# Sums of weight blocks made by adding transfers of GpSimd, and chunk 4's evacuation placed earlier

**Profiler page.** The page is one execution under the profiler, slowest core; times in us unless marked ns, Lnnn a source line. Parts: engine busy times, 40 slices in busy tenths (PEclk is TensorE's granted clock), DMA queues, the critical chain, the costliest instruction groups (busy, mean ns, idle before and its releaser), DMA issues.

```text
span 495.0 us, 6523 instructions
## 1 busy us (share of the span) xinstructions
PE 485.4 (98%) x2502; PEld 402.9 (81%) x2502; DVE 355.2 (72%) x561; ACT 262.0 (53%) x374; POOL 64.2 (13%) x66
## 2 busy tenths in 40 slices
PE   9999999999999999999999999999999999999993
PEld 8887787777778888888888888888888888888882
DVE  5888855932699958776587887765887667888643
ACT  5885353632656525645445455664675664366422
POOL 2340100100102202000020200000322240040120
PEclk9999999999999999999999999999999999999998
DMA  8989894577576452534535724448248679543304
GB/s 291 330 290 383 298 326 153 187 263 251 133 238 220 150 182 94 171 108 148 171 120 178 255 51 164 131 149 315 85 135 304 245 266 359 163 145 114 141 0 169
DMA packets 56783, 97.50 MB, mean 197 GB/s; under 512 B 4560, under 2 KB 15408, under 8 KB 56368
## 3 DMA queue, kind: packets, MB, share of 16 engines
q1 hardware_dynamic: 54544, 96.03, 57.0%
q10 hardware_dynamic: 2208, 1.06, 0.9%
HBM read 93.93 MB, written 2.10 MB: 194 GB/s over the span
## 4 chain that ended last, share of the span: by engine, by line
PE 94%; issue 2%; DVE 1%; ACT 1%; ACTq 0%; POOL 0%; POOLq 0%; DVEq 0%
PE proj L692 25%; PE proj L694 25%; PE proj L693 25%; PE b_o L988 4%; PE b_t L673 2%; PE b_p L957 2%; PE b_s L858 2%; PE proj L725 2%; PE proj L731 1%; PE proj L736 1%; PE proj L1008 1%; PE b_s L694 1%; PE b_s L692 1%; PE b_s L693 1%; PE b_p L673 0%
## 5 line engine op out<-in xcount | busy, mean ns | idle before, releaser
L1417 DVE TENSOR_TENSOR w_lo<-w_raw,w_hi 128x2048 fp32r<-128x2048 f32 x65 | 150.7, 2322 | 63.9 <-ACT w_hi L1068 63.8
L692 PE MATMUL proj<-w_hi,xT_hi 128*128 128x512 f32 x490 | 193.0, 394 | 0.0
L694 PE MATMUL proj<-w_hi,xT_lo 128*128 128x512 f32 x490 | 191.1, 390 | 0.0
L693 PE MATMUL proj<-w_lo,xT_hi 128*128 128x512 f32 x490 | 190.9, 389 | 0.0
L1068 ACT ACTIVATE w_hi<-w_raw 128x2048 fp32r<-128x2048 f32 x65 | 124.1, 1913 | 31.3 <-PE proj L694 20.4
L692 PEld LDWEIGHTS proj<-w_hi,xT_hi 128*128 128x128 f32 x490 | 92.0, 188 | 20.3 <-issue 1.6
L694 PEld LDWEIGHTS proj<-w_hi,xT_lo 128*128 128x128 f32 x490 | 92.0, 188 | 19.7
L693 PEld LDWEIGHTS proj<-w_lo,xT_hi 128*128 128x128 f32 x490 | 92.1, 188 | 18.1
L1219 ACT ACTIVATE pT<-b_p 128x512 f32<-128x512 f32 (+2 forms) x24 | 11.8, 490 | 51.2 <-PE b_p L957 51.2
L640 POOL TENSOR_TENSOR rope_a<-rope_a,rope_b 128x512 f32<-128x512 f32 (+1 forms) x12 | 15.0, 1275 | 165.5 <-DVE rope_b L1504 165.5
L1698 DVE TENSOR_TENSOR w_lo<-blk_b,w_hi 128x1024 fp32r<-128x1024 f32 x16 | 19.8, 1236 | 18.3 <-ACT w_hi L1134 18.3
(11 more groups left out here) (261 smaller groups left out, 561.9 us busy)
## 6 DMA issues: line engine op xcount, KB each, us to landing
w_raw<-in_w_in_dram SPq DMA_DIRECT2D x51, 1024.0 KB, 5.2
w_raw<-in_w_out_dram SPq DMA_DIRECT2D x14, 1024.0 KB, 5.1
xo<-in_w_ck_dram SPq DMA_DIRECT2D x4, 1024.0 KB, 8.3
xo<-in_w_cv_dram SPq DMA_DIRECT2D x4, 1024.0 KB, 7.2
w_raw<-in_w_in_dram SPq DMA_DIRECT2D x12, 256.0 KB, 6.4
Q<-in_x_dram SPq DMA_DIRECT2D x1, 2048.0 KB, 9.9
out_dram<-Q SPq DMA_DIRECT2D x8, 256.0 KB, 2.8
xo<-in_x_dram SPq DMA_DIRECT2D x3, 512.0 KB, 7.4
```

The costliest lines, as they stand in the source:

```text
L692: nc.tensor.matmul(dst, a_hi, b_hi, start=first, stop=False, skip_group_check=goes_on)
L693: nc.tensor.matmul(dst, a_hi, b_lo, start=False, stop=False, skip_group_check=goes_on)
L694: return nc.tensor.matmul(dst, a_lo, b_hi, start=False, stop=last, skip_group_check=goes_on)
L1417: nc.vector.tensor_tensor(wl, w_raw[:, u % RAW], wh.bitcast(F32), ALU.subtract).then_inc(lo_ready, 1)
```

**Timings so far.**

| what | value |
|---|---|
| median time of 3 runs | 496.91 us |
| profiled execution: its time, its span | 496.85 us, 495.0 us |
| TensorE matmuls busy | 485.4 us (98%) |
| VectorE busy | 355.2 us (72%) |
| ScalarE busy | 262.0 us (53%) |
| GpSimd busy | 64.2 us (13%) |
| chain that ended last: TensorE's share | 94% |
| granted TensorE clock, mean | 0.996 |
| DMA moved | 97.50 MB, mean 197 GB/s |
| waits of TensorE that the waits view lists | 2, each 1.0 us: one before its first matmul, one for `raw_e` of line 1645 |

**Computes.**

```python
h = rmsnorm(x, g_norm)
proj = jnp.einsum('bsd,de->bse', h, w_in)          # [256, 2048] x [2048, 7704]
...                                                # two kinds of attention, gates, norms
y = jnp.concatenate([y_moba, y_nsa], axis=-1)
out = rmsnorm(x + jnp.einsum('bse,ed->bsd', y, w_out), g_final)
```

**Modification.** The weight sums T1 to T4 of all pairs are no longer made by VectorE. GpSimd issues a transfer that reads a block from memory and adds it to a tile (`accum_op=ALU.add`). T1, T2 and T4 grow in one tile `blk_t`: B11 is loaded there, then B12, B22 and B21 are added, each after the sum before has been rounded. T3 is B22, loaded a second time into `blk_a`, plus B12. As these transfers only add, the signs move to the sums of x and of y and to the copies of middle results. Chunk 4's evacuation (`nq_sums(4)`, slot 19) moves up on VectorE ahead of that slot's rounding residual `lo`.

```diff
-        blk_b11 = sb("blk_b11", [P, 2, CW])[:, :, :]
+        blk_a = sb("blk_a", [P, 2, CW])[:, :, :]
...
         def block_raw(p, n):
-            return (blk_b11, blk_b11, blk_b11, blk_b22, blk_b22, blk_b21[p], blk_b11)[n]
+            return (blk_a, blk_t[p], blk_t[p], blk_b22, blk_a, blk_b21[p], blk_t[p])[n]
...
             def block(p, n):
+                if n == 4:
+                    sp.wait_ge(blk_lo, 7 * p + 1)
+                sp.dma_start((blk_a, blk_t[p], blk_b22, blk_b21[p], blk_a)[n],
+                             weight_block(p, ("B11", "B11", "B22", "B21", "B22")[n])).then_inc(blk_in[n], 16)
...
                 if u == 42:
                     sp.wait_ge(xs_lo_ok, 2)
                     block(Z1, 2)
+                    block(Z1, 4)
                 if u == 48:
                     sp.wait_ge(blk_lo, 7 * Z2)
-                    for n in range(4):
+                    for n in (1, 0, 2, 3):
                         block(Z2, n)
+                if u == 50:
+                    block(Z2, 4)
...
+            def t1(p):
+                pool.wait_ge(blk_in[1], 16 * (p + 1))
+                pool.dma_start(blk_t[p], weight_block(p, "B12"), accum_op=ALU.add).then_inc(blk_sum["T1"], 16)
+
+            def t2(p):
+                pool.wait_ge(blk_lo, 7 * p + 2)
+                pool.dma_start(blk_t[p], weight_block(p, "B22"), accum_op=ALU.add).then_inc(blk_sum["T2"], 16)
+
+            def t3(p):
+                pool.wait_ge(blk_in[4], 16 * (p + 1))
+                pool.dma_start(blk_a, weight_block(p, "B12"), accum_op=ALU.add).then_inc(blk_sum["T3"], 16)
+
+            def t4(p):
+                pool.wait_ge(blk_lo, 7 * p + 3)
+                pool.dma_start(blk_t[p], weight_block(p, "B21"), accum_op=ALU.add).then_inc(blk_sum["T4"], 16)
+
             for i, kind in enumerate(KINDS[:NC]):
+                if i == 1:
+                    t1(NQ_PAIR)
+                if i == 2:
+                    t2(NQ_PAIR)
+                    t3(NQ_PAIR)
+                    t4(NQ_PAIR)
+                if i == PAIRS[Z1][0]:
+                    t1(Z1)
+                    t2(Z1)
+                    t3(Z1)
+                    t4(Z1)
+                    t1(Z2)
+                if i == PAIRS[Z1][1]:
+                    t2(Z2)
+                    t3(Z2)
+                    t4(Z2)
...
+            t1(OUT_PAIR)
+            t2(OUT_PAIR)
+            t3(OUT_PAIR)
             pool.wait_ge(gfin_in, 16)
             for c in range(3):
+                if c == 1:
+                    t4(OUT_PAIR)
...
-                    act.wait_ge(blk_sum, 4 * p + {1: 1, 2: 2, 4: 3, 6: 4}[n])
+                    act.wait_ge(blk_sum[{1: "T1", 2: "T2", 4: "T3", 6: "T4"}[n]], 16 * (p + 1))
...
-                step(nc.vector.tensor_tensor(d, c, d, ALU.add), 2)
-                step(nc.vector.tensor_tensor(c, a, c, ALU.subtract), 3)
+                step(nc.vector.tensor_tensor(d, d, c, ALU.subtract), 2)
+                step(nc.vector.tensor_tensor(c, a, c, ALU.add), 3)
...
-            def t1(p):
-                dve.wait_ge(blk_in[1], 16 * (p + 1))
-                nc.vector.tensor_tensor(blk_b11, blk_b12[p], blk_b11, ALU.subtract).then_inc(blk_sum, 1)
...
                     if slot == FIRST_BLOCKS[p]:
                         block_lo(p, 0)
-                        t1(p)
                         block_lo(p, 1)
...
+                if slot == UPC * PAIRS[NQ_PAIR][1] + UPC - 1:
+                    nq_sums(PAIRS[NQ_PAIR][1])
                 if slot > 1 and rounded_at(slot) is not None and rounded_at(slot) < NU:
                     lo(rounded_at(slot))
...
-                if slot % UPC == UPC - 1 and slot < NPROJ and KINDS[slot // UPC] == "nq":
-                    nq_sums(slot // UPC)
+                if slot == UPC * PAIRS[NQ_PAIR][0] + UPC - 1:
+                    nq_sums(PAIRS[NQ_PAIR][0])
```

More of the change, by code:

```diff
@@ L60 @@
 X_PAIRS = PAIRS[:OUT_PAIR]
-FIRST_BLOCKS, T2_SLOT, EARLY = [8, 40, 48, 65], [10, 41, 49, 66], [10, 42, 50, 66]
+FIRST_BLOCKS, EARLY = [8, 40, 48, 65], [10, 42, 50, 66]
 MIDDLE_BLOCKS, LATE_BLOCKS = [11, 42, 50, 67], [11, 43, 51, 68]
@@ L347, in build_layer @@
         kcT, vpad = sb("kcT", [P, TP]), wv[:, CW:2 * CW].rearrange("p (h d) -> p h d", h=HPC)
-        blk_b11 = sb("blk_b11", [P, 2, CW])[:, :, :]
+        blk_a = sb("blk_a", [P, 2, CW])[:, :, :]
         q_blocks = [Q[:, 4 * i:4 * i + 4, :].rearrange("p a t -> p (a t)").rearrange("p (k c) -> p k c", k=2) for i in range(2)]
-        blk_b12 = [q_blocks[0]] + [nv[:, :, :, :].rearrange("p a m c -> p (a m c)").rearrange("p (k c) -> p k c", k=2)] * 3
+        blk_t = [q_blocks[0]] + [nv[:, :, :, :].rearrange("p a m c -> p (a m c)").rearrange("p (k c) -> p k c", k=2)] * 3
         blk_b21 = [q_blocks[1]] + [wv[:, :].rearrange("p (k c) -> p k c", k=2)] * 3
@@ L408, in build_layer @@
         t_out = sem("t_out")
-        blk_in = [sem(f"blk_in{i}") for i in range(4)]
+        blk_in = [sem(f"blk_in{i}") for i in range(5)]
         xs_step, xs_ok, xs_hi_ok, xs_lo_ok = sem("xs_step"), sem("xs_ok"), sem("xs_hi_ok"), sem("xs_lo_ok")
-        blk_hi, blk_lo, blk_sum = sem("blk_hi"), sem("blk_lo"), sem("blk_sum")
+        blk_hi, blk_lo = sem("blk_hi"), sem("blk_lo")
+        blk_sum = {name: sem(f"blk_{name}") for name in ("T1", "T2", "T3", "T4")}
         mid_added = sem("mid_added")
@@ L467, in block_raw, with weight_block @@
         def block_raw(p, n):
-            return (blk_b11, blk_b11, blk_b11, blk_b22, blk_b22, blk_b21[p], blk_b11)[n]
+            return (blk_a, blk_t[p], blk_t[p], blk_b22, blk_a, blk_b21[p], blk_t[p])[n]
+        def weight_block(p, name):
+            c, k0 = PAIRS[p][name[2] == "1"], 2 * (name[1] == "2")
+            w, col = (w_in, CHUNKS[c][1]) if c < NC else (w_out, (c - NC) * CW)
+            return w[0, k0 * P:(k0 + 2) * P, col:col + CW].rearrange("(k p) c -> p k c", p=P)
         def mid_bank(p, i):
@@ L538, in _ @@
                     block(NQ_PAIR, 2)
+                    block(NQ_PAIR, 4)
                 if u == 40:
@@ L560, in _ @@
                     block(OUT_PAIR, 2)
+                    block(OUT_PAIR, 4)
                 if u == RAW:
@@ L1152, in mid_out_ @@
                 m = (0, 1, 0, 1)[i]
-                nc.scalar.activation(mid_copy(p, i), mid_bank(p, i)[:, :], ACT.Copy, scale=rstd[:, m:m + 1]).then_inc(mid_out, 1)
+                scale = (nrstd if i else rstd)[:, m:m + 1]
+                nc.scalar.activation(mid_copy(p, i), mid_bank(p, i)[:, :], ACT.Copy, scale=scale).then_inc(mid_out, 1)
             def silu(i):
@@ L1652, in mid_add @@
                 a = acc[:, m, c * CW:(c + 1) * CW]
-                nc.vector.tensor_tensor(a, mid_copy(OUT_PAIR, i), a, ALU.add).then_inc(mid_added, 1)
+                nc.vector.tensor_tensor(a, a, mid_copy(OUT_PAIR, i), ALU.subtract if i else ALU.add).then_inc(mid_added, 1)
             def y_sums():
@@ L1664, in y_sums @@
                 step(nc.vector.tensor_tensor(ys, ymT_hi[:, 0:UK, :].bitcast(F32), ymT_lo[:, 0:UK, :].bitcast(F32), ALU.add), 9)
-                step(nc.vector.tensor_tensor(d, c, d, ALU.add), 10)
-                step(nc.vector.tensor_tensor(c, a, c, ALU.subtract), 11)
+                step(nc.vector.tensor_tensor(d, d, c, ALU.subtract), 10)
+                step(nc.vector.tensor_tensor(c, a, c, ALU.add), 11)
                 step(nc.vector.tensor_tensor(a, d, a, ALU.subtract), 12)
-                nc.vector.tensor_tensor(b, b, a, ALU.subtract).then_inc(xs_ok, 1)
+                nc.vector.tensor_tensor(b, b, a, ALU.add).then_inc(xs_ok, 1)
             def ys_residual():
@@ L1822, in _ @@
                         block_lo(p, 3)
-                        t3(p)
-                        if p in (NQ_PAIR, OUT_PAIR):
-                            t4(p)
                     if slot == LATE[p]:
@@ L1837, in _ @@
                     block_lo(Z1, 3)
[L1838 to L1842, removed]
                 if slot == 60:
@@ L1882, in _ @@
                         block_lo(p, 5)
-                if slot % UPC == UPC - 1 and slot < NPROJ and KINDS[slot // UPC] == "nq":
-                    nq_sums(slot // UPC)
+                if slot == UPC * PAIRS[NQ_PAIR][0] + UPC - 1:
+                    nq_sums(PAIRS[NQ_PAIR][0])
                 if slot % UPC == UPC - 1 and slot < NPROJ and KINDS[slot // UPC] == "z":
                     scaled(slot // UPC)
-                    if slot // UPC == PAIRS[Z1][1]:
-                        t4(Z2)
                 if slot in CK_SUM_SLOT:
```

**Forecast.** The prediction took TensorE, busy 485.4 of 495.0 us, to bound the kernel: 496.9 - 0.7 (evacuation) + 1.1 (Z1 stall, other pairs, extra reads) = 497.3 us, range 495.7 to 501.2; chances: faster 0.2, same 0.4, slower 0.4.

**After the run.** Run time went up by 2.1%.

The changed kernel took 507.01 us, the median of 4 runs (506.71 to 507.86), against 496.84 us of the kernel before beside it; the ratio is 1.0208, 95% interval 1.0195 to 1.022: the loss is clear, and whether it passes 2% is not. The profiled execution has a span of 505.3 us instead of 495.0.

What follows compares the result with a forecast made beforehand.

Steps and rivals of the forecast that it cites:

- TensorE bounds the kernel, so there is little to win: Whole kernel: TensorE is busy 485.4 of 495.0 us with unchanged work and after the start waits once, 0.96 us.
- 0.7 us back from the evacuation, not 1.0: Chunk 4's evacuation ahead of the rounding: 0.7 us won, as the q residual, needed by the next scores, ends no earlier.
- T1 of Z1 comes 3.7 us later, which stalls TensorE 0.8 to 1.5 us: Pair Z1: T1 lands near 291.5, not rounded at 287.78; ScalarE's order delays the next unit's residual, stalling 0.8 to 1.5 us.
- The weight residual that the prediction named: Pair Z1, next unit's residual: ended at 295.2, read at 298.12, a slack of 2.9 us against T1's 3.7 us delay.
- The other pairs start their sums earlier or have later readers; 0.2 us: Pairs other than Z1: earlier sums or later readers, so 0.2 us for them and the extra reads from memory.
- Adding transfers land in 10 us rather than 7 and hold up Z1 and Z2 alike, about 502 us: Strongest slower case: ScalarE's order costs 3 us more at Z1, nearly as much at Z2; no separate chance given.

**Why the prediction was wrong, and where it was right.**

**The main cause.** The loss of 10 us is all in pair Z2, one of the four pairs of chunks whose weight sums T1 to T4 are now made by adding transfers: with Z2's sums alone put back on VectorE the changed kernel took 496.80 us, and the kernel before 496.89 us beside it. In Z2 a sum is a chain of transfers in a row, each placed only after the one before has landed or been rounded: the load of block B11 (331.76), T1 (issued 338.00, rounded 347.32), T2 (issued 354.60, rounded 362.90); and beside it the second load of block B22 (353.94), T3 (issued 360.86, rounded 367.75). VectorE had T2 ready at 353.70 and T3 at 358.33. TensorE's next product reads T2, whose residual was ready at 365.22, and a copy of a middle result, which stands behind T2 on ScalarE and was ready at 366.06. TensorE waited 6.8 us, nearly all of it for T2 itself, came back at half its clock (2.4 to 1.2 GHz) for twelve matmuls, 2.6 us more, and never made it up. Two changes of order, alone and together, show that there are two such chains:

| Z2's T2 earlier (ahead of GpSimd's product, B11 one unit earlier) | B22's second load one unit earlier | time |
|---|---|---|
| no | no | 507.01 us |
| yes | no | 506.42 us |
| no | yes | 506.13 us |
| yes | yes | 497.22 us |

The kernel before took 496.84 to 496.90 us beside these. Against it, T3 late alone (second line) costs 9.5 us, T2 late alone (third line) 9.2 us, and both late 10.2 us: the two losses lie in the same stretch and do not add up.

**"TensorE bounds the kernel, so there is little to win": right.** After its start TensorE waited once in the kernel before, 0.96 us, for VectorE's evacuation of chunk 4, its copy of a finished result. With only chunk 4's evacuation moved the kernel took 495.90 us, 1.0 us less than before. The 20.6 us of work that VectorE lost were worth 0.2 us at most up to pair Z1: there TensorE led by 1.25 us in the changed kernel and by 1.03 us with the move alone. In the kernel before it waited for none of the sums.

**"0.7 us back from the evacuation, not 1.0": too small by 0.3 us.** The prediction kept the weight's rounding residual, which now runs behind the evacuation, at 3.38 us and let the next scores wait for it. In its new place the residual no longer ran beside GpSimd's product and took 2.28 us, and the scores did not wait.

**"T1 of Z1 comes 3.7 us later, which stalls TensorE 0.8 to 1.5 us": right in size, in part by luck.** T1 of pair Z1 was issued at 283.00 and rounded at 289.90, 6.9 us later, where 7 was the estimate; against TensorE's work it came 3.4 us later. TensorE waited 0.9 us in the changed kernel, and 1.2 and 1.3 us in variants without Z2's loss. The order on ScalarE did it, as predicted, but by another reader: TensorE waited for the keys' residual, made from a tile rounded behind T1. The weight residual that the prediction named was ready 0.9 us before it was read.

**"The other pairs start their sums earlier or have later readers; 0.2 us": this step failed.** It was said for three pairs without their rows. For pairs NQ and OUT it held: no wait of TensorE is listed there. For Z2 the term was 10.4 us. The prediction priced one transfer per T, as at Z1, and took Z2's readers to be later. But TensorE had no other work than the product with T2 from 359.3 on, and T2 was rounded at 362.90. At Z2 the load under T1 was placed only at 331.76, as SyncE had it behind a unit's load that waits for VectorE; T2 must wait for T1 to be rounded, and then stood behind a product of 4.59 us in GpSimd's order (ready to go at 349.64, issued at 354.60); and T3 needs a load of its own, behind a unit that waits for VectorE. The prediction counted the transfers' times and not the order of the queues that place them.

**"Adding transfers land in 10 us rather than 7 and hold up Z1 and Z2 alike, about 502 us": right in part.** T1 of Z1 took 6.9 us from issue to rounding, but T1 and T2 of Z2 took 9.3 and 8.3 us, and ScalarE stood waiting for both. With 7 us each T2 would have been rounded up to 3.6 us earlier (2.3 and 1.3 us, an estimate from these times), of the 9.2 us that it came late. The rest is the number of transfers in a row and their late placing, and the half clock, which no term held, added to it. Slow transfers and the 10.5 MB more from memory do not cost this by themselves: with both chains placed earlier T1 of Z2 took 10.4 us to its rounding and all of these bytes still moved, and the kernel took 497.22 us.

**What to carry to other kernels.**

Taking work from an engine that nobody waits for gains nothing, and the latency that replaces it can cost: 1.2 us of VectorE became 7 us from issue to use. Where work turns into transfers, draw the chain for each stage on its own, with what each transfer must wait for and what stands before it in its queue, since the tightest stage sets the price; one stage's row does not speak for the others. When two such chains end close together, mending one shows almost nothing (506.42 and 506.13 us instead of 507.01), and only both together give the time back (497.22 us).

**What the runs showed of the hardware that was not expected.**

- TensorE at full clock (2.4 GHz, granted 1.00 until it ran dry at 359.3 us) stood 6.8 us and then worked at half (1.2 GHz): twelve matmuls of 512 columns started 0.43 us apart instead of 0.227. Here the clock added 2.6 us to the wait's 6.8.
- A subtraction of two SBUF tiles on VectorE, 2.29 us alone, took 3.29 us beside GpSimd's product in the changed kernel and 5.64 us where that product ran undivided from 351.27 to 354.28; the subtraction had been issued at 350.79 and ended 2.15 us after the product. The Trainium skill, "SBUF — State Buffer", section "SBUF: two separate sides", says that a VectorE instruction with two SBUF inputs and a GpSimd instruction that reads SBUF contend for a shared port pair, which the one that starts first holds for the whole instruction while the other is fully blocked. The 2.15 us left after the product agree with a full block. That the one that starts first holds the ports the trace does not bear out: the record of the subtraction begins 0.48 us before that of the product, and yet it was the subtraction that stood.
- An adding transfer of 512 KB took 7.6 us from issue to landing (median of six into `nv`; 7.6 to 10.5 for the other tiles), a plain weight load of that size into `blk_a` 6.8 us (5.8 to 11.6 for the others), so adding shows no clear price of its own. By the fit in the Trainium skill, "DMA: Bandwidth & Descriptors", section "Anatomy of one DMA — SWDGE (gpsimd) path" (2.0 us and the bytes at 436 GB/s), the estimate for 512 KB would be 3.2 us. The section gives it for transfers on GpSimd's path without a word on adding; the trace does not agree, and its 7.6 us, among other traffic, decides.
